# Fetching the modulation weights at other places of the down phase

## The chip, the cores and the metric

The kernel runs on one core of a Trainium2 chip. The metric is device time in microseconds (us). A span is the time from the first to the last instruction of one profiled execution.

## The reference

Two transformer blocks of two layers each, on 256 tokens of width 1024, all in float32. The first block's layers are feed forward, mixer, feed forward; its four feed-forward parts are called ffn0 to ffn3 here. The second block scales and shifts its activations by six vectors for each layer, which come from one condition vector `c` and a large weight matrix:

```python
def swiglu(h, w_in, w_out):
    a, b = jnp.split(h @ w_in, 2, axis=-1)
    return (jax.nn.silu(a) * b) @ w_out
...
    x = x + 0.5 * swiglu(rmsnorm(x, g[0]), ffn_w_in[layer, 0], ffn_w_out[layer, 0])
...
    c_act = jax.nn.silu(c)
    for l in range(DEPTH):
        ada = c_act @ w_ada[l] + b_ada[l]
```

`w_in` is 1024 x 5632, `w_out` 2816 x 1024, and `w_ada[l]` 1024 x 6144.

## The kernel before

The program is one order of stages, written out by hand for each engine: rms0, ffn0, rms1, even mixer, rms2, ffn1, rms3, ffn2, rms4, odd mixer, rms5, ffn3, the final norm, and then for each of the second block's layers a mixer (mix) and a squared-ReLU feed forward (sq). Engines meet through counting semaphores, and each engine runs its own list in order. That holds for SP too, which issues all DMAs from one list: a wait in it holds up every DMA written behind it.

**Weights in chunks.** All weights of the products come as chunks of at most 2048 columns on 128 partitions (1024 KB). Each passes three rings of three buffers, `raw`, `wh` and `wl`:
- `load(c)` on SP (L601, or L603 inside a loop) brings chunk c into `raw[c % 3]`. It waits until `lo` of chunk c-3 is done, which is the last reader of that buffer.
- `hi(c)` on ScalarE (L1258) rounds the chunk to fp32r in `wh`. It waits for the load, and for TensorE to be done with chunk c-3.
- `lo(c)` on VectorE (L1640) stores raw minus high part in `wl`.
- TensorE (L824, L825 in the feed forwards) multiplies both parts, and waits for `lo` of the chunk.

**A feed forward.** The up phase has 11 steps of two chunks (one for a, one for b). The down phase has 12 chunks d0 to d11: four groups g of three chunks j, with 8, 8 and 6 tiles of 128 rows. So d2, d5, d8 and d11 are 768 KB, the others 1024 KB. In step d of the down phase ScalarE does `hi` and VectorE does `lo` of the chunk three places further on (of d+3). SP's load in its own step d is for chunk d itself; since it waits for `lo` of the chunk three places back, SP is up to six steps ahead of VectorE. Behind d1 of the later groups (d4, d7, d10) TensorE runs four small matmuls that sum squares for the next norm (L813).

**The ada tiles.** The matrix `w_ada` comes as 48 tiles of 1024 KB, 12 in each ffn, numbered n = 0 to 11. They use two slots of their own (`ada_raw`, slot n % 2). SP's `load_ada(n, ...)` (L608 to L613) waits until dot n-2 has freed the slot, then issues the tile; this is fetch n below. VectorE's `ada_dots(s, n)` (L1670 to L1681) waits for the tile and reduces its two halves against silu(c) (L1676), then adds the bias (L1681); this is dot n. Dots 0 to 6 and fetches 0 to 6 are in the up phase. In the down phase two tables say where the rest stands: `ADA_AFTER` puts dot n behind step d's `lo` on VectorE, `ADA_FETCH` puts fetch n behind step d's load on SP. The sums are used first after ffn1 and after ffn3.

The loop on SP that reads the table:

```python
            for g, j, c, k, n in down_chunks(s):
                load(c)
                d = len(DOWN["ffn"]) * g + j
                if s in ADA_OF and d in ADA_FETCH:
                    n = ADA_FETCH[d]
                    load_ada(n, n % 2, ada_summed.at(s, n - 1))
```

`ada_summed.at(s, n - 1)` is the count that holds when dots 0 to n-2 are done. VectorE's side is `ADA_AFTER = {1: 7, 3: 8, 4: 9, 6: 10, 9: 11}`.

Of the kernel before, what the change touches and what calls it, by code (L numbers as in the profile page):

```python
# [174 lines left out]
def build(nc, A, out, upto=None):  # L175
# [391 lines left out]
        ada_made.plan(s, 1)  # L567

    ADA_AFTER = {1: 7, 3: 8, 4: 9, 6: 10, 9: 11}
    ADA_FETCH = {1: 7, 3: 8, 7: 9, 9: 10, 10: 11}  # L570

    def ada_landed(s, n):

# [8 lines left out]
    def _(sp):  # L582
# [22 lines left out]
        def sp_ffn(s):  # L605
            n_in, steps = ffn_chunks(s)
            c0 = base[s]
            def load_ada(n, slot, times):  # L608

                l, first = ADA_OF[s]  # L610
                if times is not None:
                    sp.wait_ge(ada_summed.sem, times)
                sp.dma_start(ada_raw[:, slot, :], A["ada"][bass.ds(n + (24 * l + first), 1), :, :].rearrange("o p n -> (o p) n")).then_inc(ada_loaded[slot].sem, 16)  # L613
# [22 lines left out]
# [6 lines that stand above are left out]
# [1550 lines left out]
```

## Time and profile before

| | |
|---|---|
| median of 3 runs | 1914.48 us (1904.48 to 1916.41) |
| the profiled execution | 1916.41 us |
| its span | 1914.7 us |
| TensorE matmul busy | 1798.9 us, 94% of the span |
| VectorE busy | 1318.2 us, 69% |
| ScalarE busy | 953.1 us, 50% |
| DMA | 348.24 MB, mean 182 GB/s |
| mean granted TensorE clock | 0.964 of full speed |

Engines in the rows: PE is TensorE's matmuls, PEld its weight loads, DVE VectorE, ACT ScalarE, POOL GpSimd, SPq the list of the sync engine that issues DMAs. L with a number is a line of the kernel. In a time line a row gives start, duration, engine, line, operation, the tile written and the tiles read, the shape and a count; in square brackets stands how long the engine sat idle before it and whose end released it. The granted clock is a share of 2.4 GHz: 1.00 is 2.4 GHz and 0.50 is 1.2 GHz.

### The profile page before, as it was taken

The numbers are of one execution on the slowest core, as the hardware profiler recorded it, in microseconds if no ns is written. First come the engines' busy times: TensorE is split into PE (matmuls) and PEld (weight loads), VectorE is DVE, ScalarE is ACT, GpSimd is POOL, SyncE is SP. The second block draws the span as 40 slices with busy tenths as digits, with TensorE's granted clock in tenths as the row PEclk, the third lists the DMA queues.
The fourth block names the chain that finished last, engine by engine and source line by source line (L and its number), as shares of the span: only waits on it lengthen the run. The fifth ranks groups of instructions, "written<-read, shape, count | busy, mean of one in ns | idle before, by whom it ended". The sixth has DMA issues, their size and how long they took to land.

```text
span 1914.7 us, 27475 instructions
## 1 busy us (share of the span) xinstructions
PE 1798.9 (94%) x11078; PEld 1587.5 (83%) x11078; DVE 1318.2 (69%) x1732; ACT 953.1 (50%) x1171; POOL 254.4 (13%) x199
## 2 busy tenths in 40 slices
PE   7999999999989998978999899998999899889997
PEld 6888797888878887857888798887888789788886
DVE  5886545587777767565777779767754599668643
ACT  6553455445445544455554345746543438555432
POOL 1000000000030020030000039800000089300000
PEclk9999897999999999999999999999999899999998
DMA  7676342367657666412676643333554343235550
GB/s 278 255 263 257 132 156 87 144 230 258 260 203 262 250 222 245 183 67 89 243 262 235 227 154 132 133 132 124 187 194 176 110 147 141 110 116 201 189 189 30
DMA packets 53229, 348.24 MB, mean 182 GB/s; under 512 B 6769, under 2 KB 10114, under 8 KB 13058
## 3 DMA queue, kind: packets, MB, share of 16 engines
q1 hardware_dynamic: 53122, 346.73, 49.6%
q8 instruction: 78, 1.28, 0.3%
q14 instruction: 29, 0.24, 0.0%
HBM read 345.65 MB, written 1.05 MB: 181 GB/s over the span
## 4 chain that ended last, share of the span: by engine, by line
PE 52%; issue 36%; POOL 5%; DVE 4%; ACT 2%; POOLq 0%; DMA 0%; SPq 0%; ACTq 0%; DVEq 0%
PE bank L825 25%; PE bank L824 13%; POOL arena L771 5%; PE bank L790 3%; PE bank L791 3%; PE bank L792 3%; PE bank L813 1%; ACT wh L1258 1%; DVE wl L1640 1%; PE bank L1225 1%; DVE rstd L1651 0%; DVE arena L1823 0%; DMA raw<-in_chunks 0%; PE bank L1146 0%; PE bank L1116 0%
## 5 line engine op out<-in xcount | busy, mean ns | idle before, releaser
L1640 DVE TENSOR_TENSOR wl<-raw,wh 128x2048 fp32r<-128x2048 f32 (+1 forms) x279 | 639.9, 2294 | 327.2 <-ACT wh L1258 327.1
L825 PE MATMUL bank<-xx,wh 128*128 128x512 f32 x1920 | 685.1, 401 | 0.0
L1258 ACT ACTIVATE wh<-raw 128x2048 fp32r<-128x2048 f32 (+1 forms) x279 | 525.8, 1885 | 236.0 <-PE bank L825 200.7
L824 PE MATMUL bank<-xx,wl 128*128 128x256 f32 x1920 | 544.8, 284 | 25.1 <-DVE xx L1647 16.2
L825 PEld LDWEIGHTS bank<-xx,wh 128*128 128x128 f32 x1920 | 365.9, 191 | 88.1
L825 PE MATMUL bank<-hx,wh 128*128 128x512 f32 x1216 | 427.4, 395 | 0.0
L824 PEld LDWEIGHTS bank<-xx,wl 128*128 128x128 f32 x1920 | 368.5, 192 | 27.7 <-issue 26.7
L790 PE MATMUL bank<-xx,wh 128*128 128x256 f32 x1136 | 334.2, 294 | 20.8 <-DVE xx L2013 8.3
L824 PE MATMUL bank<-hx,wl 128*128 128x256 f32 x1216 | 344.8, 284 | 0.0
L791 PE MATMUL bank<-xx,wh 128*128 128x256 f32 x1136 | 328.8, 289 | 0.0
L792 PE MATMUL bank<-xx,wl 128*128 128x256 f32 x1136 | 328.2, 289 | 0.0
L825 PEld LDWEIGHTS bank<-hx,wh 128*128 128x128 f32 x1216 | 228.3, 188 | 54.0
L790 PEld LDWEIGHTS bank<-xx,wh 128*128 128x128 f32 x1136 | 225.3, 198 | 31.6 <-issue 27.0
L824 PEld LDWEIGHTS bank<-hx,wl 128*128 128x128 f32 x1216 | 229.0, 188 | 0.9 <-DVE wl L1640 0.4
L791 PEld LDWEIGHTS bank<-xx,wh 128*128 128x128 f32 x1136 | 225.4, 198 | 0.4 <-issue 0.2
L792 PEld LDWEIGHTS bank<-xx,wl 128*128 128x128 f32 x1136 | 225.4, 198 | 0.0
L773 POOL TENSOR_TENSOR arena<-arena 128x512 f32<-128x512 f32 x60 | 117.1, 1952 | 4.7
L1676 DVE CUSTOM_DVE_ANT_0 arena<-arena,csil 128x1024 f32<-128x1024 f32 x96 | 114.6, 1230 | 0.0
L1353 ACT ACTIVATE arena<-bank 128x512 f32<-128x512 f32 x55 | 32.9, 598 | 141.6 <-PE bank L792 141.4
L771 POOL TENSOR_TENSOR arena<-arena,vecT 128x512 f32 x60 | 86.7, 1444 | 0.0
L1312 ACT ACTIVATE arena<-bank 128x512 f32<-128x512 f32 x44 | 26.4, 599 | 112.9 <-PE bank L825 112.9
L766 POOL TENSOR_SCALAR arena<-arena,vecT 128x256 f32<-128x256 f32 x4 | 2.2, 561 | 570.5 <-DVE arena L2060 570.5
(258 smaller groups left out, 1644.3 us busy)
## 6 DMA issues: line engine op xcount, KB each, us to landing
raw<-in_chunks SPq DMA_DIRECT2D x263, 1024.0 KB, 4.8
arena<-in_ada SPq DMA_DIRECT2D x48, 1024.0 KB, 4.9
raw<-in_chunks SPq DMA_DIRECT2D x16, 768.0 KB, 4.3
arena<-in_bias_rows SPq DMA_DIRECT2D x1, 2048.0 KB, 17.7
x<-in_x SPq DMA_DIRECT2D x4, 256.0 KB, 4.0
arena<-in_w_uk SPq DMA_DIRECT2D x1, 1024.0 KB, 4.8
arena<-in_w_uv SPq DMA_DIRECT2D x1, 1024.0 KB, 9.7
out<-x SPq DMA_DIRECT2D x8, 128.0 KB, 2.1
```

The lines of the kernel that those rows point to most:

```text
L771: pool.tensor_tensor(ptmp[:, b, :, :], hpad[:, 2:4, bass.ds(g * 2 + (1 + b), T)], w, ALU.mult).then_inc(pool_step.sem, 1)
L773: pool.tensor_tensor(acc, acc, ptmp[:, b, :, :], ALU.add).then_inc(pool_step.sem, 1)
L790: pe.matmul(o, wa, ma, start=start, stop=False, **kw)
L791: pe.matmul(o, wa, mb, start=False, stop=False, **kw)
L792: return pe.matmul(o, wb, ma, start=False, stop=stop, **kw)
L824: pe.matmul(o[:, 0:T], lo_w, halves[:, 0, :], start=start, stop=False, skip_group_check=True)
L825: return pe.matmul(o.rearrange("p (h t) -> p h t", h=2), hi_w, halves, start=False, stop=stop, skip_group_check=True)
L1258: act.activation(wh[:, c % RING, at], raw[:, c % RING, at], ACT.Copy).then_inc(hi_made.sem, 1)
L1312: act.activation(ra, psum[:, 4:6, T:2 * T], ACT.Copy).then_inc(right_out.sem, 1)
L1353: act.activation(pj[:, n, :], bank[2 + n % 2][:, :], func).then_inc(proj_out.sem, 1)
L1640: dve.tensor_tensor(wl[:, c % RING, at], raw[:, c % RING, at], wh[:, c % RING, at].bitcast(F32), ALU.subtract).then_inc(lo_made.sem, 1)
L1676: last = dve.tensor_tensor_reduce(w, w, csil[:, :], 1.0, 0.0, ALU.mult, ALU.add, dots[:, n % 2, j:j + 1])
```

## The change

One table changes: the places on SP of fetches 7 to 11 of each ffn. The dots stay where they are, and so do all waits' conditions.

```diff
--- before.py
+++ after.py
@@ -567,7 +567,7 @@
         ada_made.plan(s, 1)
 
     ADA_AFTER = {1: 7, 3: 8, 4: 9, 6: 10, 9: 11}
-    ADA_FETCH = {1: 7, 3: 8, 7: 9, 9: 10, 10: 11}
+    ADA_FETCH = {0: 7, 1: 8, 4: 9, 6: 10, 7: 11}
 
     def ada_landed(s, n):
```

| fetch | behind the load of, before | after |
|---|---|---|
| 7 | d1 | d0 |
| 8 | d3 | d1 |
| 9 | d7 | d4 |
| 10 | d9 | d6 |
| 11 | d10 | d7 |

## Rows read from the trace of the kernel before

**Rows 1.** Busy time by stretch (time, PE, PEld, DVE, ACT, POOL, clock, DMA share, GB/s).
```profile
120.00:205.00 85.00, 85.00 (x488) 74.58 (x487) 61.26 (x75) 36.67 (x33) 0.00 (x0) 1.00 0.66 245
```
**Rows 2.** SP's waits, 120 to 210 us: total us, times, longest us.
```profile
SPq L613 <- DVE dots L1676: 10.9, 5, 2.5
```
**Rows 3.** SP's time line (start us, us, instruction), down phases of ffn0, ffn2, ffn3.
```profile
140.46 0.33 SPq L613 DMA_DIRECT2D arena<-in_ada  x1
...
147.72 0.33 SPq L601 DMA_DIRECT2D raw<-in_chunks  x1
...
161.62 0.33 SPq L613 DMA_DIRECT2D arena<-in_ada  x1
...
171.32 0.33 SPq L613 DMA_DIRECT2D arena<-in_ada  x1
...
709.72 0.33 SPq L613 DMA_DIRECT2D arena<-in_ada  x1
...
1047.89 0.33 SPq L613 DMA_DIRECT2D arena<-in_ada  x1
```
**Rows 4.** ScalarE's time line, ffn0 and (last row) ffn2.
```profile
144.40 1.48 ACT L1258 ACTIVATE wh<-raw 128x1536 fp32r<-128x1536 f32 x1
...
155.06 1.92 ACT L1258 ACTIVATE wh<-raw 128x2048 fp32r<-128x2048 f32 x1 [3.63 <-PE bank L825]
159.22 1.49 ACT L1258 ACTIVATE wh<-raw 128x1536 fp32r<-128x1536 f32 x1 [2.24 <-PE bank L825]
...
181.06 1.92 ACT L1258 ACTIVATE wh<-raw 128x2048 fp32r<-128x2048 f32 x1 [2.25 <-PE bank L825]
...
715.11 0.42 ACT L1536 ACTIVATE even_const<-even_const 128x256 f32<-128x256 f32 x1 [10.47 <-POOL even_const L759]
```
**Rows 5.** SP's time line in ffn0's up phase: one burst.
```profile
37.01 0.33 SPq L613 DMA_DIRECT2D arena<-in_ada  x1
37.62 0.93 SPq L603 DMA_DIRECT2D raw<-in_chunks  x2
```
**Rows 6.** DMA issues at 37.01, 37.62, 38.22 and 164.80: size, us to landing.
```profile
arena<-in_ada SPq DMA_DIRECT2D x1, 1024.0 KB, 4.7
raw<-in_chunks SPq DMA_DIRECT2D x1, 1024.0 KB, 6.6
raw<-in_chunks SPq DMA_DIRECT2D x1, 1024.0 KB, 8.4
raw<-in_chunks SPq DMA_DIRECT2D x1, 768.0 KB, 4.2
```
**Rows 7.** VectorE's time line, ffn0's down phase: lo of d4 and d5.
```profile
157.01 2.29 DVE L1640 TENSOR_TENSOR wl<-raw,wh 128x2048 fp32r<-128x2048 f32 x1 [3.25 <-ACT wh L1258]
...
163.03 1.75 DVE L1640 TENSOR_TENSOR wl<-raw,wh 128x1536 fp32r<-128x1536 f32 x1
```
**Rows 8.** TensorE's time line: statistics behind d7 in ffn0, ffn2, ffn3.
```profile
186.46 1.02 PE L813 MATMUL bank<-xn,ones 128*128 128x256 f32 x4
...
734.39 1.03 PE L813 MATMUL bank<-xn,ones 128*128 128x256 f32 x4
...
1072.75 1.02 PE L813 MATMUL bank<-xn,ones 128*128 128x256 f32 x4
```
**Rows 9.** Busy time by stretch (columns as in rows 1), ahead of ffn1's up phase.
```profile
362.00:363.00 1.00, 0.24 (x2) 0.00 (x0) 0.21 (x1) 0.70 (x2) 0.00 (x0) 1.00 1.02 434
...
364.00:365.00 1.00, 0.00 (x0) 0.00 (x0) 0.96 (x3) 0.26 (x2) 0.00 (x0) 0.76 0.99 418
366.00:367.00 1.00, 0.88 (x3) 0.82 (x4) 1.00 (x3) 0.42 (x1) 0.00 (x0) 0.50 0.14 57
371.00:372.00 1.00, 1.00 (x6) 0.87 (x6) 0.00 (x0) 1.00 (x1) 0.00 (x0) 0.83 0.00 0
```
**Rows 10.** Busy time by stretch (columns as in rows 1), two stretches of dense transfers.
```profile
170.00:180.00 10.00, 10.00 (x57) 8.68 (x57) 9.15 (x16) 4.16 (x4) 0.00 (x0) 1.00 0.95 364
39.00:46.00 7.00, 7.00 (x42) 6.16 (x41) 4.18 (x4) 4.37 (x5) 0.00 (x0) 1.00 1.00 421
```

## Prediction

> I number the twelve chunks of an ffn's down phase d0 to d11, as `ADA_FETCH` does. d2, d5, d8 and d11 hold 768 KB, the others 1024 KB. Fetch n and dot n are the load and the reduction of ada tile n. All times are from ffn0 unless another ffn is named.
>
> **What bounds the kernel now.** First the busy time by stretch: through the end of ffn0's up phase and nearly all its down phase TensorE is busy 85.00 of 85.00 us at full clock, while the DMA engines are at 0.66 of their time [rows 1]. So here TensorE sets the time. Anything that makes it wait adds to the span one for one, and anything that only relieves ScalarE, VectorE or the DMA engines adds nothing. Next, the DMA queue's own waits: SP issues chunks and ada tiles from one in-order queue, and its five waits at L613 in this stretch all end with a dot of VectorE [rows 2]. So SP reaches a fetch before the tile's slot is free, and stands there. That costs nothing as long as the chunk loads written behind the fetch are not yet due. Then the time lines: of SP, to see which chunk loads would be behind which fetch; of ScalarE and VectorE, to see when each chunk is split into its high part (hi, L1258) and low part (lo, L1640); and of TensorE's statistics matmuls, which mark where a chunk ends.
>
> **What the change does.** No instruction is added or removed. Five SP instructions and their waits move ahead of chunk loads: fetch 7 ahead of the load of d1, fetch 8 ahead of d2 and d3, fetch 9 ahead of d5, d6 and d7, fetch 10 ahead of d7, d8 and d9, fetch 11 ahead of d8, d9 and d10. Each fetch still waits for dot n-2, which frees its slot. In the trace the fetches already go out at the moment that dot ends (fetch 9 at 161.62, as the two reductions and the add behind them end) [rows 3]. Its issue is set by the dot, so it cannot go earlier. What the change moves is the chunk loads, and it moves them later.
>
> **Cost of the first two moves: nothing.** Fetch 8 goes out at 140.46 [rows 3], and now the load of d2 stands behind it. It is the second transfer of a burst, so it lands about 6.7 us later (next part), at 147.2. Its hi began at 144.40 [rows 4] and moves 2.8 us. ScalarE then copies the last h tile late by as much, and VectorE's lo of d2 and hl of that tile end by about 151.2 (147.2 + 1.49 + 1.75, and under 1 us for the tile). TensorE wants both when it has finished d1, at 155.06: ScalarE's hi of d4 starts there because it waits for that chunk [rows 4]. The cover is 3.9 us. The load of d1 stands behind fetch 7, which goes out a whole up step of two chunks ahead of fetch 8, while d1 is wanted only one chunk ahead of d2; so it has more room. Without this cover the price would be those 2.8 us in each ffn.
>
> **Cost of fetches 9 to 11: a chain.** Three prices first.
> - A burst: with an ada tile issued at 37.01 and two chunks at 37.62 and 38.22 (the row of two ends at 38.55 and an issue takes 0.33), these landed 4.7, 6.6 and 8.4 us after their own issue, so 4.7, 7.2 and 9.6 us after the first issue [rows 5, 6]. They come one after another, some 2.45 us apart. A chunk of 768 KB saves 0.5 us (4.2 against 4.7) [rows 6].
> - From a landing to the next fetch, where the chunk is followed by a dot: hi starts at 155.06, lo at 157.01, the next fetch goes out at 161.62 [rows 3, 4, 7], 6.56 us. To the end of lo alone it is 157.01 + 2.29 - 155.06 = 4.24 us.
> - For a 768 KB chunk, hi and lo take 1.49 + 1.75 and 0.03 between them, 3.27 us [rows 4, 7].
>
> Let A be the issue of fetch 9, 161.62. Before, the load of d5 had gone out at 147.72 [rows 3], and those of d6 and d7 also ahead of A. Now:
> - d5 follows fetch 9 and lands at A + 7.2 - 0.5 = A + 6.7 (168.3; its hi began at 159.22 before). d6 lands third, at A + 9.6 - 0.5 = A + 9.1.
> - hi, lo and dot 8 follow d6, so fetch 10 goes out at A + 9.1 + 6.56 = A + 15.7. In the old order it went out at 171.32, A + 9.7.
> - d7 is second behind it: A + 15.7 + 7.2 = A + 22.9. Its lo ends at A + 27.1 (188.7). TensorE was done with d6 at 181.06 [rows 4], or 0.2 us later behind the late d5 (see the first rival), so it stalls some 7.5 us. This is the first large stall.
> - Dot 9 and fetch 11: A + 22.9 + 6.56 = A + 29.4. d8 is second behind it and small: A + 29.4 + 6.7 = A + 36.1. Its lo ends at A + 39.4 (201.0).
> - TensorE began d8 when the statistics matmuls ended, at 186.46 + 1.02 = 187.5 [rows 8]. It now begins at 201.0, 13.5 us later.
>
> d9 lands one place behind d8 and is ready at about A + 42.8, while TensorE needs 4.2 us for d8. d10 and d11 have no fetch in front that waits. So the chain ends there, and nothing gives it back, since TensorE was full.
>
> The other three ffns have the same code. In ffn2 and ffn3 fetch 9 went out at 709.72 and 1047.89 [rows 3] and the statistics matmuls ended at 735.42 and 1073.77 [rows 8]. Adding 39.4 to the first two and subtracting gives 13.7 and 13.5 us. ffn1 has the pattern of ffn3, and I take 13.5 us. In ffn2 the rotary sines hold ScalarE until 715.11 + 0.42 = 715.5 [rows 4], ahead of the landing of d5 at 716.4, and change nothing. Sum over the four: 54.2 us.
>
> **The clock.** A stall in this stretch is not only idle time. Ahead of ffn1, TensorE stopped at 362.2, its granted clock fell to 0.5 at about 364.5, it resumed at 366.1 and the clock rose at about 371.3 [rows 9]: 5.2 us of work at 1.2 GHz instead of 2.4 GHz, a loss of up to 2.6 us. The stall before d7 (7.5 us) is longer than that idle time of 3.9 us, so the clock falls in it. Its loss is hidden: d7 then ends near 197.5 instead of 195.2, still ahead of the 201.0 at which d8 comes. The remaining wait before d8 is 3.5 us, of the size of that idle time, so I take it that the clock falls here too. The slow clock after d8 is hidden by nothing. I take 2.3 us for it, a little under the 2.6, since the matmuls do not spend all their time at the clock. The bounds are 0 (it stays up) and 5 us (both losses count). Four times 2.3 is 9.2 us.
>
> **Sum.** 54.2 + 9.2 = 63.4 us. The profiled execution took 1916.41 us with a span of 1914.7, and would come to 1979.8. It lies 1.9 us above the median of the runs, 1914.48, so I predict 1978 us.
>
> **Transfers, by row and by page.** The burst prices above belong to a stretch that moved 421 GB/s (39 to 46 us); another busy stretch moved 364 GB/s (170 to 180) [rows 10]. At 364, each 1024 KB takes 2.88 us instead of 2.49. The chain waits for 2.75, 2 and 1.75 such units, 6.5 in all, which makes 2.5 us more for each ffn, 10 us in all, 1988 us. The Trainium skill, "DMA: Bandwidth & Descriptors", section "Specifications", states about 358 GB/s from HBM for one core. An estimate by that page is 2.93 us for 1024 KB and 11 us more over the four ffns, about 1989 us. The row of 421 GB/s is above the page's figure, so I go by the row.
>
> **Rivals.**
> - *The chunk loads have enough slack* (not slower). The raw ring runs ahead of TensorE, and d5 was loaded 11.5 us before its hi began. For: the move of d5 by 14.2 us alone is nearly absorbed, as its lo would end at 171.6, and TensorE began d5 near 171.4: 181.06 less 5.4 us for d6 (as d7 takes from 181.06 to 186.46) and 4.2 us for d5 (as d2 takes from 155.06 to 159.22). Against: it decides at d8, whose lo would have to end by A + 25.9, and three landings with two dots between them sum to A + 39.4. It holds only if SP does not stop at a waiting fetch, or if a burst lands whole in a third of the time. Time: 1914 us.
> - *Earlier ada tiles help* (faster). VectorE would wait less for tiles. Against: in the waits of this stretch no dot waits for a DMA, and the issue times are set by dots. There is nothing to win, at most the run-to-run difference. A price of 1 % would need 5 us for each ffn where TensorE has no idle time. Time: 1910 us.
> - *The clock stays up*: 1914.5 + 54.2 = 1969 us. For: the wait before d8 is a little shorter than the row's 3.9 us of idle time. Against: in the row the clock fell well before that idle time was over.
> - *Slower transfers*, as above: 1988 us.
>
> **How the numbers follow.** The chain with one clock loss each has 0.60, clock up 0.15, slower transfers or both clock losses 0.15, slack 0.07, faster 0.03. The range takes in the first three: from the lowest run, 1904.5 + 54.2 = 1959, raised to 1961, to the highest, 1916.4 + 54.2 + 20 for both clock losses = 1991, set at 1992. Differences of 1 % or less are about what a measurement of this kernel cannot tell from none: slower by more 0.90, same 0.08, faster 0.02 (part of the faster case would stay within 1 %).
>
> **What would show it.** In the time line of SP the loads of d5, d7 and d8 should stand directly behind fetches 9, 10 and 11, these at A, A + 15.7 and A + 29.4. TensorE's waits should name lo (L1640) at d7 and d8, about 7 and 3.5 us, in each of the four ffns, with the clock at 0.5 behind them. ScalarE's hi should wait for a DMA in place of TensorE. Mix and sq stages should be unchanged. The prediction is wrong if TensorE's idle time in these down phases stays near nothing, or if fetch 10 goes out at its old distance of 9.7 us from fetch 9.

## The result, and the profile after

| | before | after |
|---|---|---|
| median | 1911.99 us (4 runs) | 1976.53 us (4 runs) |
| range of the runs | 1904.48 to 1916.41 | 1972.31 to 1980.42 |
| span of the profiled execution | 1914.7 us | 1981.7 us |
| mean granted TensorE clock | 0.964 | 0.952 |

The ratio is 1.035, with a 95 % interval of 1.0324 to 1.0375: the change makes the kernel 64.5 us slower. I had forecast 1978 us, 63.5 us over the 1914.48 us that the first three runs of the kernel before gave; with the fourth their median is 1911.99. One of the six runs of e10_warm_short, further down, took 2224.62 us at a mean granted clock of 0.747, where the others had 0.980 to 0.982, and the ratio of that kernel leaves it out.

No engine has more instructions than before. From the page of the kernel after, part 1, part 2's clock line and groups of part 5 (columns: busy us, mean ns; idle before and what ended it):

```profile
PE 1822.1 (92%) x11078; PEld 1599.7 (81%) x11078; DVE 1318.3 (67%) x1732; ACT 952.4 (48%) x1171; POOL 253.7 (13%) x199
...
PEclk9998898899989998998999899998999899999998
...
L1258 ACT ACTIVATE wh<-raw 128x2048 fp32r<-128x2048 f32 (+1 forms) x279 | 525.7, 1884 | 310.9 <-DMA raw<-in_chunks 153.4
...
L825 PE MATMUL bank<-hx,wh 128*128 128x512 f32 x1216 | 442.6, 405 | 0.0
...
L824 PE MATMUL bank<-hx,wl 128*128 128x256 f32 x1216 | 352.6, 290 | 31.5 <-DVE wl L1640 31.5
```

The last two groups, TensorE's products of the down phases, on the page of the kernel before:

```profile
L825 PE MATMUL bank<-hx,wh 128*128 128x512 f32 x1216 | 427.4, 395 | 0.0
...
L824 PE MATMUL bank<-hx,wl 128*128 128x256 f32 x1216 | 344.8, 284 | 0.0
```

VectorE and ScalarE are as busy as before. What is new is who waits. ScalarE's hi now waits 153.4 us for DMAs, and TensorE waits 31.5 us for lo in the down phases, where the same group had waited for nothing before. TensorE is also busy for 23.2 us more (1822.1 against 1798.9) with the same number of products, and 23.0 us of that are in these two groups. Most of it, 16.8 us, lies in d7 and d8, the chunks behind the two stalls shown below.

SP's time line in ffn0, kernel after. The five fetches are at their new places:

```profile
130.35 0.33 SPq L613 DMA_DIRECT2D arena<-in_ada  x1
...
141.66 0.33 SPq L613 DMA_DIRECT2D arena<-in_ada  x1
142.03 2.95 SPq L601 DMA_DIRECT2D raw<-in_chunks  x3
163.24 0.33 SPq L613 DMA_DIRECT2D arena<-in_ada  x1
163.61 0.90 SPq L601 DMA_DIRECT2D raw<-in_chunks  x2
179.19 0.33 SPq L613 DMA_DIRECT2D arena<-in_ada  x1
179.56 0.43 SPq L601 DMA_DIRECT2D raw<-in_chunks  x1
193.11 0.33 SPq L613 DMA_DIRECT2D arena<-in_ada  x1
193.48 13.61 SPq L601 DMA_DIRECT2D raw<-in_chunks  x5
```

Fetch 9 goes out at A = 163.24, the end of its dot. d5 and d6 follow it at once. Fetch 10 goes out at A + 15.95, with d7 behind it, and fetch 11 at A + 29.87, with d8 first of the five behind it. Before, fetch 10 had gone out at A + 9.7 [rows 3].

The landings of the transfers issued at 163.24, 163.61, 164.08 and 179.56, kernel after (size, us to landing), answering to [rows 6]:

```profile
arena<-in_ada SPq DMA_DIRECT2D x1, 1024.0 KB, 4.8
raw<-in_chunks SPq DMA_DIRECT2D x1, 768.0 KB, 6.5
raw<-in_chunks SPq DMA_DIRECT2D x1, 1024.0 KB, 8.5
raw<-in_chunks SPq DMA_DIRECT2D x1, 1024.0 KB, 7.0
```

d5 lands at A + 6.9, d6 at A + 9.4, d7 7.4 us after fetch 10. ScalarE's hi of d5, d7 and d8, kernel after, answering to [rows 4]:

```profile
170.12 1.49 ACT L1258 ACTIVATE wh<-raw 128x1536 fp32r<-128x1536 f32 x1 [11.53 <-DMA raw<-in_chunks]
...
186.56 1.91 ACT L1258 ACTIVATE wh<-raw 128x2048 fp32r<-128x2048 f32 x1 [12.00 <-DMA raw<-in_chunks]
200.00 1.48 ACT L1258 ACTIVATE wh<-raw 128x1536 fp32r<-128x1536 f32 x1 [11.53 <-DMA raw<-in_chunks]
201.39 0.70 ACT L1267 ACTIVATE xn<-x 128x256 f32<-128x256 f32 x2
```

Where TensorE had released these instructions, a DMA does now, after 12 us of idle time. The last row is the squares for the next norm. They stand behind the hi of d8 in ScalarE's list and come as late as it does. TensorE's time line, kernel after, the rows that follow idle time:

```profile
173.46 0.38 PE L824 MATMUL bank<-hx,wl 128*128 128x256 f32 x1 [0.36 <-DVE wl L1640]
...
190.84 0.58 PE L824 MATMUL bank<-hx,wl 128*128 128x256 f32 x1 [7.24 <-DVE wl L1640]
...
201.84 1.17 PE L813 MATMUL bank<-xn,ones 128*128 128x256 f32 x4 [2.79 <-ACT xn L1267]
...
203.33 0.58 PE L824 MATMUL bank<-hx,wl 128*128 128x256 f32 x1 [0.32 <-DVE wl L1640]
```

TensorE idles 7.24 us before d7. Before d8 it idles 2.79 us ahead of the statistics, which wait for those squares, and only 0.32 us for the lo of d8 itself. In ffn3 the wait at the statistics is 3.60 us, and there is none for lo. In the kernel before there was no idle time here, and the first product of d8 began before the row of the statistics had ended:

```profile
186.46 1.02 PE L813 MATMUL bank<-xn,ones 128*128 128x256 f32 x4
187.13 0.47 PE L824 MATMUL bank<-hx,wl 128*128 128x256 f32 x1
```

Busy time by stretch, kernel after, columns as in rows 1. The clock is the third number from the end:

```profile
185.00:186.00 1.00, 0.00 (x0) 0.00 (x0) 0.00 (x0) 0.00 (x0) 0.00 (x0) 0.87 0.74 311
...
195.00:196.00 1.00, 1.00 (x5) 0.90 (x4) 0.00 (x0) 0.00 (x0) 0.00 (x0) 0.51 0.87 360
196.00:197.00 1.00, 1.00 (x7) 0.87 (x7) 0.00 (x0) 0.00 (x0) 0.00 (x0) 1.00 1.02 434
...
202.00:203.00 1.00, 1.00 (x4) 0.52 (x4) 1.00 (x1) 0.60 (x2) 0.00 (x0) 0.90 1.05 442
...
204.00:205.00 1.00, 1.00 (x5) 0.81 (x5) 0.56 (x1) 0.43 (x2) 0.00 (x0) 0.50 0.62 225
...
206.00:207.00 1.00, 1.00 (x7) 0.85 (x6) 1.00 (x2) 0.89 (x1) 0.00 (x0) 0.90 0.54 217
```

The clock fell at about 185.7, in the first stall, and rose at 196.0, 5.1 us after TensorE had resumed. It fell again at 202.8 and rose at about 206.2, 2.9 us after d8 had begun.

**Where the 65 us are.** The moves show best in the time from the end of dot 7 (A) to the reciprocal of the next norm (VectorE, L1651). It was 49.5, 49.7, 49.6 and 49.8 us in ffn0 to ffn3 and is now 65.6, 66.8, 65.7 and 66.2. The sum grows from 198.7 to 264.3 us, by 65.6. The span grew by 67.0, so all but 1.4 us of it lie here. I use this sum for the experiments too, since it leaves out what varies in the rest of the kernel.

### The profile page after: what moved, and what is told of

It is laid out like the page before. It is cut to its first block, busy times and chain, and to the rows that moved or that the text cites. A ratio compares the mean times of both kernels' runs of the same rounds, so it can differ in the third digit from the quotient of the medians.

```text
span 1981.7 us, 27475 instructions
## 1 busy us (share of the span) xinstructions
PE 1822.1 (92%) x11078; PEld 1599.7 (81%) x11078; DVE 1318.3 (67%) x1732; ACT 952.4 (48%) x1171; POOL 253.7 (13%) x199
## 4 chain that ended last, share of the span: by engine, by line
PE 44%; issue 36%; DVE 6%; POOL 5%; DMA 4%; ACT 3%; POOLq 0%; SPq 0%; ACTq 0%; DVEq 0%
PE bank L825 21%; PE bank L824 11%; POOL arena L771 4%; DMA raw<-in_chunks 4%; PE bank L790 3%; PE bank L792 3%; PE bank L791 3%; DVE wl L1640 2%; ACT wh L1258 2%; DVE arena L1676 1%; PE bank L813 1%; PE bank L1225 0%; DVE rstd L1651 0%; PE bank L999 0%; PE bank L1146 0%
## 5 line engine op out<-in xcount | busy, mean ns | idle before, releaser
L1258 ACT ACTIVATE wh<-raw 128x2048 fp32r<-128x2048 f32 (+1 forms) x279 | 525.7, 1884 | 310.9 <-DMA raw<-in_chunks 153.4
L825 PE MATMUL bank<-hx,wh 128*128 128x512 f32 x1216 | 442.6, 405 | 0.0
L824 PE MATMUL bank<-hx,wl 128*128 128x256 f32 x1216 | 352.6, 290 | 31.5 <-DVE wl L1640 31.5
L825 PEld LDWEIGHTS bank<-hx,wh 128*128 128x128 f32 x1216 | 235.9, 194 | 57.1
L824 PEld LDWEIGHTS bank<-hx,wl 128*128 128x128 f32 x1216 | 237.0, 195 | 36.0 <-DVE wl L1640 35.7
```

What stands on the lines that cost most here:

```text
L824: pe.matmul(o[:, 0:T], lo_w, halves[:, 0, :], start=start, stop=False, skip_group_check=True)
L825: return pe.matmul(o.rearrange("p (h t) -> p h t", h=2), hi_w, halves, start=False, stop=stop, skip_group_check=True)
L1258: act.activation(wh[:, c % RING, at], raw[:, c % RING, at], ACT.Copy).then_inc(hi_made.sem, 1)
```

## The experiments

Each ratio is against the kernel before on the same chip. "Down sum" is the change of the sum just defined, in one profiled execution.

| run | us | before | ratio, 95 % interval | down sum |
|---|---|---|---|---|
| e0_after | 1976.96 | 1914.14 | 1.0328 (1.0284 to 1.0372) | +64.9 |
| e1_first_two | 1910.81 | 1909.97 | 1.0010 (0.9988 to 1.0031) | -0.5 |
| e2_last_three | 1979.46 | 1909.97 | 1.0364 (1.0332 to 1.0396) | +64.0 |
| e3_only_9 | 1917.24 | 1909.97 | 1.0034 (1.0019 to 1.0049) | +5.2 |
| e4_9_and_10 | 1955.67 | 1909.97 | 1.0240 (1.0211 to 1.0270) | +42.7 |
| e5_third_slot | 1911.91 | 1914.14 | 0.9990 (0.9965 to 1.0015) | 0.0 |
| e6_wait_only | 1948.57 | 1914.14 | 1.0189 (1.0148 to 1.0230) | +35.7 |
| e7_fillers | 1976.11 | 1914.14 | 1.0319 (1.0273 to 1.0364) | +64.5 |
| e8_half_way | 1920.38 | 1914.10 | 1.0029 (1.0007 to 1.0050) | +7.7 |
| e9_warm_norms | 1909.95 | 1914.10 | 0.9977 (0.9961 to 0.9993) | |
| e10_warm_short | 1897.70 | 1911.79 | 0.9925 (0.9899 to 0.9951) | |
| e11_one_stall_warm | 1948.46 | 1911.79 | 1.0198 (1.0167 to 1.0229) | +39.6 |

The changed kernel was run once more as the measure of its chip:

> The changed kernel once more, as the measure for the other runs of this chip: +60 to +68 us against before.

It came out at +62.8 us.

### Which moves cost

```diff
-    ADA_FETCH = {1: 7, 3: 8, 7: 9, 9: 10, 10: 11}
+    ADA_FETCH = {0: 7, 1: 8, 7: 9, 9: 10, 10: 11}    (e1_first_two)
+    ADA_FETCH = {1: 7, 3: 8, 4: 9, 6: 10, 7: 11}     (e2_last_three)
```

> Only fetches 7 and 8 stand at their new places (behind d0 and d1); 9, 10 and 11 as before. Theory (a chain of SP's waits from fetch 9 on): no change, within 5 us of before; hi of d2 moves some 3 us and is covered by TensorE's work on d0 and d1. Rival (each moved fetch costs its share, by the waiting or by the crowding of transfers): two fifths of the loss, some +26 us.

> Only fetches 9, 10 and 11 stand at their new places (behind d4, d6, d7); 7 and 8 as before. Theory: the whole loss, +60 to +68 us, with TensorE's stalls before d7 and d8. Rival (each moved fetch costs its share): three fifths, some +39 us.

The first two moves cost nothing, and the last three the whole: +69.5 us, 1.5 above the range that I had given, and +64.0 in the down sum, inside it. That a moved fetch costs its share falls twice: e1 would have been +26 us, and e2 +39 instead of +69.5.

```diff
-    ADA_FETCH = {1: 7, 3: 8, 7: 9, 9: 10, 10: 11}
+    ADA_FETCH = {1: 7, 3: 8, 4: 9, 9: 10, 10: 11}    (e3_only_9)
+    ADA_FETCH = {1: 7, 3: 8, 4: 9, 6: 10, 10: 11}    (e4_9_and_10)
+    ADA_FETCH = {1: 7, 3: 8, 5: 9, 7: 10, 8: 11}     (e8_half_way)
```

> Only fetch 9 is moved (behind d4), so SP waits for dot 7 ahead of the loads of d5, d6 and d7; 10 and 11 as before. Theory: one link of the chain is within the slack: d5 lands at A + 6.7, d6 at A + 9.1, d7 at A + 11.6, its lo ends at A + 18 and TensorE wants it at A + 19.4; 0 to +4 us in all. Rival (each wait costs by itself): a third of the loss, +20 us or more.

> Fetches 9 and 10 are moved (behind d4 and d6), fetch 11 as before. Theory: the stall before d7 is there (lo of d7 ends at A + 27.1, 7.2 to 7.5 us late), the one before d8 is gone (d8 lands right behind d7), and the slow clock after the stall, hidden in the changed kernel by the wait for d8, now counts: 4 times 9.5, +36 to +42 us. If the clock costs nothing: 4 times 7.3, +29 us. Rival (a share for each moved fetch): +44 us with no stall of more than 5 us anywhere.

> Fetches 9, 10 and 11 stand one step of the down phase later than in the changed kernel (behind d5, d7, d8), fetches 7 and 8 as before. Theory (a chain with slack): d5 is no longer behind a wait; d6 lands at A + 7.2, so fetch 10 goes out at A + 13.8, d8 is second behind it and small and lands at A + 20.5, its lo ends at A + 23.8 where TensorE wants it at A + 25.9; 0 to +6 us in all, most of it at d9. Rival (the loss grows evenly with how early the fetches stand, two thirds of the way here): +40 us.

One link costs 7.3 us in all, two cost 45.7, three cost 69.5. That is what a chain with slack does: the first link uses up the slack, each further one lands on TensorE. e3 was a little above its range, by 3.3 us in time and 1.2 in the down sum. In its trace lo of d5 ends at A + 10.2 in ffn0, and TensorE begins d5 there, where the statistics ahead of it had ended at A + 9.5. In e4 lo of d7 ends at A + 27.4 to 27.7, as in the changed kernel (27.5 to 27.7), and lo of d8 at A + 33 instead of A + 40. Its longest stall is 7.4 us, so the share rival is out there too, although its +44 us lay near the time. One step later for each of the three fetches (e8) brings nearly all of the loss back: +6.3 us, just above what I had given, where an even loss would be +40. In its traces dot 8 ends at A + 13.9, as worked out.

### Is it the wait, or the transfer?

e5 gives the ada tiles a third slot. The order of DMAs stays that of the changed kernel; only the waits become easy:

```diff
-    ada_raw = c.take(2 * CHUNK, "p (b n) -> p b n", b=2)
+    ada_raw = c.take(3 * CHUNK, "p (b n) -> p b n", b=3)
+    SLOT = {n: n % 2 for n in range(9)} | {9: 2, 10: 1, 11: 0}
+    FREE = {7: 6, 8: 7, 9: 7, 10: 8, 11: 9}
...
-                    load_ada(n, n % 2, ada_summed.at(s, n - 1))
+                    load_ada(n, SLOT[n], ada_summed.at(s, FREE[n]))
```

> The fetches stand at the changed kernel's places, but a third slot for ada tiles lets fetch 9 go out without a wait and lets fetches 10 and 11 wait for dots 7 and 8 in place of 8 and 9. The number of transfers and their order are those of the changed kernel. Theory (SP stands at waiting fetches): the loss is gone, within 5 us of before. Rival (the transfer of an ada tile ahead of the chunks, or the crowding, is what costs): the loss stays, +50 us or more.

The loss is gone: ratio 0.999, down sum 0.0. SP's time line of e5 in ffn0 and its busy time by stretch:

```profile
161.41 0.33 SPq L617 DMA_DIRECT2D arena<-in_ada  x1
161.79 0.43 SPq L605 DMA_DIRECT2D raw<-in_chunks  x1
...
171.12 0.33 SPq L617 DMA_DIRECT2D arena<-in_ada  x1
171.50 11.62 SPq L605 DMA_DIRECT2D raw<-in_chunks  x4
```

```profile
120.00:205.00 85.00, 85.00 (x487) 74.58 (x486) 61.37 (x75) 36.73 (x33) 0.00 (x0) 1.00 0.63 246
```

These are fetches 10 and 11. They wait for dots 7 and 8, one dot earlier each, and TensorE is busy 85.00 of 85.00 us again, as in [rows 1]. So neither the order of the transfers nor their number costs anything here, and SP's stop at a wait does.

e6 is the other half: SP waits where the changed kernel does, and issues the ada tiles where the kernel before does.

```diff
-    ADA_FETCH = {0: 7, 1: 8, 4: 9, 6: 10, 7: 11}
+    ADA_FETCH = {1: 7, 3: 8, 7: 9, 9: 10, 10: 11}
+    ADA_WAIT = {0: 7, 1: 8, 4: 9, 6: 10, 7: 11}
...
+                if s in ADA_OF and d in ADA_WAIT:
+                    sp.wait_ge(ada_summed.sem, ada_summed.at(s, ADA_WAIT[d] - 1))
```

> SP waits for the dots at the changed kernel's places, but issues the ada tiles at the places of before. Theory: the loads of d5, d7 and d8 go out first after their waits and land 2.5 us sooner each: lo of d7 ends at A + 22.2 (2.7 us late), lo of d8 at A + 32.0 (6.1 us late); 4 times 6.1 is +24 us, and up to +34 us if the clock falls in the short stalls. Rival (the wait alone makes the whole loss): +60 us. Rival (only the transfers ahead of the chunks cost): within 5 us of before.

+34.4 us, at the upper end of what I had given, and both rivals fall. The clock did fall in the short stalls: d7 took 7.3 to 7.5 us from first to last product, where the kernel before has 5.4 to 5.5. In its trace lo of d7 ends at A + 22.5 to 23.3 and lo of d8 at A + 32.6 to 33.3, within 1.3 us of what was worked out. So about half of the loss is the waits alone. The other half is that the tile, issued when the wait ends, also goes ahead of the chunk that is by then late, some 2.5 us for each link. ffn1 is an exception, with +13.6 us where the others have +7.0 to +7.7. There the lo of a chunk far behind d8 is late (A + 52.5 instead of 48.1). Dot 11 and small work on the six vectors follow it in VectorE's list, ahead of the last addition to x, whose squares the next statistics want. TensorE's row for these statistics in e6, and then in the kernel before:

```profile
578.30 2.07 PE L816 MATMUL bank<-xn,ones 128*128 128x256 f32 x4 [7.11 <-ACT xn L1270]
```

```profile
559.09 1.13 PE L813 MATMUL bank<-xn,ones 128*128 128x256 f32 x4 [1.62 <-ACT xn L1267]
```

The 5.5 us between the two waits, and 0.9 us by which the statistics themselves take longer, are what ffn1 has on top. In the changed kernel the same wait is 2.45 us.

### What the clock takes

```diff
+        def fill(count):
+
+            for n in range(count):
+                pe.matmul(bank[7], xx[:, 0, 0, 0:P], xx[:, 0, :, :].rearrange("p h t -> p (h t)"), start=True, stop=True)
...
+                if KIND[s] == "ffn" and (g, j) == (2, 1):
+                    fill(28)                          (ahead of the wait for d7: e7_fillers, and e11_one_stall_warm with the table of e4)
...
+                    if KIND[s] == "ffn" and g == 2:
+                        fill(19)                      (ahead of the statistics behind d7: e7_fillers alone)
```

> The changed kernel with idle products of TensorE (28 of 512 columns ahead of its wait for d7, 19 ahead of the statistics behind d7, into a free bank; their results are not used), sized to end inside the two stalls. Theory (part of the loss is the slow clock after the stalls): the clock stays at 2.4 GHz, and 5 to 9 us of the loss come back against the changed kernel. Rival (the chain of loads alone sets the time): the same time as the changed kernel.

> The kernel of e4_9_and_10 (one stall in each ffn, before d7, nothing behind it that hides the slow clock) with 28 idle products ahead of the wait for d7, some 6.4 us of an 8 us stall. In e4's trace TensorE was at 0.50 for 5.7 us behind the stall. Theory (the clock is part of that kernel's loss): 2 to 2.8 us in each ffn come back, so +32 to +37 us against before in place of the +46 of e4. Rival (the loads alone set it): +43 to +46 us.

e7 gave no time back (1.0319 against 1.0328), although its mean clock was 0.961 against 0.951. By time alone this decides nothing: each of the two intervals is some 9 us wide to either side, as much as the theory had to give. The trace splits it. From the start of its first product to the end of its last, d8 took 5.8, 6.0, 6.0 and 6.6 us in the changed kernel and 4.5 us in all four ffns of e7, as in the kernel before (4.5 to 4.6). From the end of lo of d8 to the reciprocal it took 24.2, 27.6, 24.3 and 24.3 us, against 25.6, 26.6, 25.7 and 26.2 in the changed kernel. So three ffns won 1.4 to 1.9 us each, and ffn1 lost 1.0, as its statistics waited 3.97 us instead of 2.45. At the same time lo of d8 itself ended 0.6 to 1.1 us later in ffn1 to ffn3, because bursts landed later; the net is nothing.

e11 puts the same question where nothing hides the slow clock, with e4 as its measure: 1.0198 against 1.0240, or +36.7 us against +45.7, inside the range of the theory. Busy time by stretch, first e4 and then e11:

```profile
184.00:186.00 2.00, 0.00 (x0) 0.00 (x0) 0.00 (x0) 1.14 (x1) 0.00 (x0) 0.63 1.02 402
...
190.00:192.00 2.00, 2.00 (x8) 1.71 (x7) 1.97 (x7) 0.00 (x0) 0.00 (x0) 0.50 0.83 279
```

```profile
184.00:186.00 2.00, 2.00 (x11) 1.65 (x10) 0.00 (x0) 1.64 (x1) 0.00 (x0) 1.00 1.02 410
...
190.00:192.00 2.00, 2.00 (x13) 1.72 (x12) 1.97 (x7) 0.00 (x0) 0.00 (x0) 1.00 0.84 340
```

Behind the stall TensorE runs 8 products in 2 us in e4 and 13 in e11, and d7 as a whole takes 7.5 to 8.5 us in e4 and 5.8 to 5.9 in e11. From the end of lo of d7 to the reciprocal e11 is 1.3 to 2.5 us shorter in each ffn, 7.3 in all. Part of that is again taken by later landings, so the down sum falls by 3.1 only. The two kernels ran on different chips and the intervals of their ratios overlap, so their difference in time, 9 us, is not sure; what the clock costs is shown by the stretches from the traces.

### A version that beats both

The kernel before has gaps in TensorE's work too, around the statistics of each norm, and a slow clock behind them [rows 9]. e9 fills them with products whose results are not used:

```diff
+        def fill(count):
+
+            for n in range(count):
+                pe.matmul(bank[5][:, 0:T], ones[:, :], cmask[:, 0:T], start=True, stop=True)
...
+            if after_ffn:
+                fill(6)                               (e10: 3)
             pe_stats(...)
+            if s != "rms0":
+                fill(11 if after_ffn else 14)         (e10: 6 and 8)
...
+            fill(8)                                   (layer norms, between the two statistics; e10: 4)
...
+                fill(12)                              (layer norms, behind them; e10: 9)
```

> The kernel before with idle products of TensorE (6 to 14 of 256 columns, results not used, into a free bank) in the gaps around the statistics of the norms, each sized to end inside its gap. The clock fell in those gaps and stayed low for some 4 to 5 us of the work behind each. Theory (the slow clock behind a gap costs time where TensorE sets the pace): some 1.5 us at each of 10 to 11 gaps come back, -10 to -20 us against before. Rival (what comes behind the gap is held by other engines, or the fillers delay the work): within 5 us of before, or slower.

-4.1 us, less than I had expected and inside what the rival gave. TensorE's time line behind ffn0 in e9 and then in e10 shows why:

```profile
209.83 2.75 PE L802 MATMUL bank<-cmask,ones 128*128 128x256 f32 x12
...
213.28 4.91 PE L802 MATMUL bank<-cmask,ones 128*128 128x256 f32 x22
```

```profile
210.47 1.46 PE L802 MATMUL bank<-cmask,ones 128*128 128x256 f32 x6
...
213.23 2.75 PE L802 MATMUL bank<-cmask,ones 128*128 128x256 f32 x12
```

A product of float32 operands shows as two of 0.22 us. So the fillers of e9 were twice as long as I had reckoned and longer than their gaps of 1.63 and 2.96 us. With about half as many they fit:

> The fillers of e9_warm_norms, halved: in its trace each took 0.43 us, so six took 2.75 us in a gap of 1.63 us and eleven took 4.9 us in one of 2.96 us, and delayed the work behind them. Now 3, 6, 8, 4 and 9 of them, 1.3 to 3.9 us, end inside their gaps. Theory: with the delay gone, the clock's part comes back, -10 to -20 us against the kernel before. Rival: what follows the gaps is not set by TensorE's clock, within 5 us of before.

1897.70 us, 0.9925 of the kernel before (0.9899 to 0.9951), 14.1 us faster. The stretch of [rows 9] in the kernel before and then in e10:

```profile
360.00:374.00 14.00, 10.13 (x43) 8.47 (x42) 9.56 (x18) 7.36 (x13) 0.00 (x0) 0.76 0.39 150
```

```profile
360.00:374.00 14.00, 13.58 (x70) 11.51 (x69) 9.08 (x19) 8.49 (x16) 0.00 (x0) 1.00 0.39 151
```

The clock stays at 1.00 where it had been 0.76. The fillers count as busy time in the second row.

## Why the prediction was right, and where it was not

- **The bound.** Right. TensorE had no idle time in this stretch, so each wait added to the span. 65.6 of the 67.0 us of span are in the four down phases.
- **The change moves chunk loads, not fetches.** Right. Fetch 9 still goes out at the end of its dot; e5 and e6 show that SP's stop at the wait is what starts the loss.
- **The first two moves cost nothing.** Right (e1: 1.001). The hi of d2 was released by a DMA, 2.6 us after ScalarE was free, and nothing behind it was late.
- **The chain.** Right in mechanism and near in size. Against A + 15.7, 27.1, 29.4 and 39.4, ffn0 showed A + 15.95, 27.5, 29.87 and 40.0. The terms were about 0.2 us short at each landing. Against the A + 25.9 (A + 25.7 in ffn2) from which I had reckoned, lo of d8 ends 14.1 to 14.4 us late in each ffn, 56.9 in all, where I had 54.2. I had also read that start too late: I took the end of the statistics, at 187.48, and the first product of d8 stands at 187.13 in the kernel before. From first row to first row d8 begins 14.6 to 14.8 us later in each ffn, 58.7 in all.
- **The first link.** Too small. I had 0.2 us of delay at d5. I reckoned backwards from d7 that TensorE wanted it at A + 9.8. It wanted it at A + 9.5 and got it at A + 10.2. In the changed kernel this is hidden by the later stalls. Alone, in e3, d5 ends 0.8 to 1.2 us late in each ffn, 3.8 of the +5.2 us; another 1.2 us are at the statistics behind ffn1.
- **What TensorE waits for before d8.** Wrong. I said that the waits at d7 and d8 would name lo, 7 and 3.5 us. At d7 it did, for 7.24 us. Before d8 2.79 us are at the statistics, for ScalarE's squares, and 0.32 us for lo. I had left out what stands behind the waiting hi in ScalarE's list. The time is the same only because both come from one landing and the lo ends last.
- **The clock.** The first loss is hidden, as forecast, and e4, where the later wait is gone, shows it. The term for the second was too large: 2.3 us for each ffn, 9.2 in all, against 1.3 to 2.0 us, 6.1 in all, by which d8 takes longer than in the kernel before, and which e7 takes away. The clock was low for 2.9 us of the work behind d8 in ffn0, where I had taken the 5.2 us of [rows 9]. The 65.6 us are then 58.7 for the later start of d8, 6.1 for the slow clock in it, and 0.8 at the statistics behind ffn1, which I had not reckoned with. So 58.7 + 6.9 stands for 54.2 + 9.2: the terms were off by more than the sum, and the sum came close because their errors went opposite ways.
- **Transfers at a lower rate.** The rival did not come. The second (768 KB) and third (1024 KB) of the burst behind fetch 9 landed 2.1 and 2.5 us after the one ahead, where the slower price was 2.88 us for 1024 KB, and the stretch from 196 to 197 us moved 434 GB/s. By this row too, the figure of about 358 GB/s under "Specifications" of "DMA: Bandwidth & Descriptors" in the Trainium skill does not bound one core running alone; the measurement decides.
- **Slack, faster.** Neither came. The slack rival decides at d8, as written; e3 and e8 show the slack, which covers nearly all of one link, or of three links that each begin a step later.

## What to carry to other kernels

In a queue that runs in order, a transfer that must wait belongs behind all transfers that are due before its wait ends; moved ahead, it does not go out sooner and holds the others. Look for the loop: here the held load releases the dot that the next fetch waits for, so three small moves add up to a chain, while one is nearly free. And when an instruction is made late, read what else stands behind it on its engine, since the wait may show there under another name. A gap of TensorE can be filled with products that nobody needs, if they are timed to end inside it; one that is too long takes back what the clock gives.

## What the runs showed of the hardware that I had not expected

At the same granted clock of 1.00, the same instructions of ffn0's up phase went at two paces. ScalarE's hi, one for each chunk, in the kernel before and then in the kernel after:

```profile
100.03 1.91 ACT L1258 ACTIVATE wh<-raw 128x2048 fp32r<-128x2048 f32 x1
105.57 1.91 ACT L1258 ACTIVATE wh<-raw 128x2048 fp32r<-128x2048 f32 x1
```

```profile
100.59 1.91 ACT L1258 ACTIVATE wh<-raw 128x2048 fp32r<-128x2048 f32 x1
106.25 1.91 ACT L1258 ACTIVATE wh<-raw 128x2048 fp32r<-128x2048 f32 x1
```

5.54 us for a chunk against 5.66, 2 %. Both paces occur in one execution: in the kernel before, two chunks of ffn1's down phase came 5.66 us apart. This is large enough to make the 12 us between the fastest and slowest runs of one kernel, though no run shows that it does; what sets it stays open.

A single 1024 KB transfer mostly landed in 4.7 to 4.8 us, but now and then later with nothing in flight ahead of it. Fetch 9 of ffn2 in e11:

```profile
arena<-in_ada SPq DMA_DIRECT2D x1, 1024.0 KB, 6.2
```

In a chain of landings such a delay goes through to the end. So does one inside a burst: d7 landed 8.1 us after its issue in ffn2 of e7, 7.0 in ffn0 of the changed kernel. Where loads run ahead, as in the down phases of the kernel before, TensorE showed no wait for one.
